# Eight more modulation tiles in the second layer's input projection, none in its output projection

**Trace summary.** The page is one execution under the profiler, slowest core; times in us unless marked ns, Lnnn a source line. Parts: engine busy times, 40 slices in busy tenths (PEclk is TensorE's granted clock), DMA queues, the critical chain, the costliest instruction groups (busy, mean ns, idle before and its releaser), DMA issues. The chain is left out here.

```text
span 2477.1 us, 37753 instructions
## 1 busy us (share of the span) xinstructions
PE 2347.7 (95%) x11671; PEld 1916.6 (77%) x11671; DVE 1916.7 (77%) x4361; ACT 1156.8 (47%) x2034; POOL 153.6 (6%) x170
## 2 busy tenths in 40 slices
PE   7998998898998999999999989899899999999997
PEld 5776466676787888888888856688788888888886
DVE  5677677856998788888888856599877777777776
ACT  5674237242186544444444435415844444444443
POOL 1000000000252000000000000014400000000000
PEclk9999989999999999999999999999999999999999
DMA  6523640654113667666666741212155555555553
GB/s 252 185 105 128 237 171 1 221 195 145 60 52 111 229 254 254 250 255 257 254 249 255 259 167 69 85 70 84 35 195 187 191 193 192 186 189 194 192 188 136
DMA packets 144614, 429.31 MB, mean 173 GB/s; under 512 B 15230, under 2 KB 21374, under 8 KB 144510
## 3 DMA queue, kind: packets, MB, share of 16 engines
q1 hardware_dynamic: 144510, 428.08, 48.7%
HBM read 426.99 MB, written 1.05 MB: 173 GB/s over the span
## 5 line engine op out<-in xcount | busy, mean ns | idle before, releaser
L3384 PE MATMUL bank<-v_parts,weighted_high 128*128 128x512 f32 x1952 | 530.1, 393 | 5.5 <-DVE weighted_low L3524 5.5
L3370 PE MATMUL bank<-h_t_parts,u_t_high 128*128 128x512 f32 x1824 | 450.5, 389 | 0.0
L3384 PEld LDWEIGHTS bank<-v_parts,weighted_high 128*128 128x128 f32 x1952 | 352.2, 189 | 69.8 <-issue 6.7
L3370 PEld LDWEIGHTS bank<-h_t_parts,u_t_high 128*128 128x128 f32 x1824 | 342.4, 188 | 71.0
L3464 ACT ACTIVATE activated<-activated 128x256 f32<-128x256 f32 x228 | 95.5, 419 | 478.0 <-DVE activated L3512 478.0
L3445 ACT ACTIVATE u_t_high<-u_ring 128x1024 fp32r<-128x1024 f32 x228 | 241.4, 1059 | 161.0 <-DMA u_ring<-in_peer_u 159.6
L3384 PE MATMUL bank<-v_parts,weighted_low 128*128 128x512 f32 x976 | 302.4, 391 | 0.0
L3499 DVE TENSOR_TENSOR u_t_low<-u_ring,u_t_high 128x1024 fp32r<-128x1024 f32 x228 | 278.7, 1222 | 27.5 <-ACT u_t_high L3445 24.1
L3506 DVE TENSOR_TENSOR v_parts<-v_ring,v_parts 128x1024 fp32r<-128x1024 f32 x242 | 294.4, 1217 | 3.3 <-ACT v_parts L3452 3.3
L3452 ACT ACTIVATE v_parts<-v_ring 128x1024 fp32r<-128x1024 f32 x242 | 255.1, 1054 | 70.9 <-PE bank L3384 70.1
L3373 PEld LDWEIGHTS bank<-h_t_parts,u_t_low 128*128 128x128 f32 x1824 | 248.8, 190 | 17.8
(11 more groups left out here) (591 smaller groups left out, 3562.8 us busy)
## 6 DMA issues: line engine op xcount, KB each, us to landing
v_ring<-in_peer_v SPq DMA_DIRECT2D x244, 512.0 KB, 3.3
u_ring<-in_peer_u SPq DMA_DIRECT2D x228, 512.0 KB, 4.5
panel<-in_l_w_in SPq DMA_DIRECT2D x15, 2048.0 KB, 8.1
late_tiles<-in_ada_w SPq DMA_DIRECT2D x54, 512.0 KB, 4.3
mod_ring<-in_ada_w SPq DMA_DIRECT2D x42, 512.0 KB, 4.6
panel<-in_peer_w_q SPq DMA_DIRECT2D x8, 2048.0 KB, 7.7
panel<-in_l_w_out SPq DMA_DIRECT2D x4, 2560.0 KB, 8.7
early_u<-in_peer_u SPq DMA_DIRECT2D x20, 512.0 KB, 3.4
```

What stands on the lines that cost most here:

```text
L3370: nc.tensor.matmul(banks[2 + k][:, :], UTH[:, k, j, :], H2[:, j, :, :].rearrange("p a s -> p (a s)"), start=(j == 0), stop=False, skip_gro ...
L3384: last = nc.tensor.matmul(banks[4 + 2 * t + half][:, :], w[:, t * P:(t + 1) * P], v[k][:, half * 512:(half + 1) * 512], start=opens and n ...
```

**Old kernel.**

- median of three runs: 2478.16 us (2474.22 to 2480.01)
- profiled execution: 2478.34 us, span 2477.1 us
- mean granted TensorE clock: 0.984
- TensorE matmuls busy: 2347.7 us (95%)
- VectorE busy: 1916.7 us (77%)
- ScalarE busy: 1156.8 us (47%)
- modulation tiles made with these instructions: 42, 1224 ns each (median)

**Computes.**

```python
# first_block: two mixing layers; the second is the odd one
h = rms_norm(x, norm_g)
c_a, c_b, c_g, d_q, d_kv, d_bg, d_g, m_q, m_g = split_cols(h @ w_in, ODD_SPLITS)
y_c = conformer_conv(c_a, c_b, ...) * silu(c_g)       # starts from c_a * sigmoid(c_b)
y_d = nsa(...) * silu(d_g)
y_m = memory_attention(m_q, ...) * silu(m_g)
x = x + concatenate([y_c, y_d, y_m]) @ w_out
# second_block: each layer scales and shifts by a modulation vector
mod = silu(c) @ ada_w[l] + ada_b[l]                   # 1024 x 6144 for each of two layers
sh1, sc1, g1, sh2, sc2, g2 = split(mod, 6)
h = rmsnorm(x, norm_mix_g[l]) * (1.0 + sc1) + sh1     # first use: the stage behind h @ w_out
```

**Change tried.** The input projection makes 44 steps (22 tiles) instead of 28 (14 tiles), all of them where the fourteen were, ahead of the product. The output projection makes none instead of 16 steps (8 tiles). SyncE's list in the input projection is in a new order: the loads of eight tiles, the fourth panel, the loads of seven tiles, the fifth panel, the loads of seven tiles, and then the other panels. The total of 42 tiles, their arithmetic and the ring are the same.

```diff
             def _(sp):
                 issue_early(sp)
-                modulation.load(sp, 28)
-                for p in range(ps[0], ps[-1] + 1):
+                modulation.load(sp, 16)
+                load_panels(sp, ps[0] + 3)
+                modulation.load(sp, 14)
+                load_panels(sp, ps[0] + 4)
+                modulation.load(sp, 14)
+                for p in range(ps[0] + 2, ps[-1] + 1):
                     load_panels(sp, p + 3)
@@ odd_input, VectorE
                 turned_dve(dve)
-                modulation.add(f, dve, 28)
+                modulation.add(f, dve, 44)
                 dve.wait_ge(acc_free["a"], evacuated(3))
                 v.tensor_tensor(flat(0, 512), flat(0, 512), flat(512, 512), ALU.mult).then_inc(glu_done, 1)
@@ odd_output
-                     at_dve={...}, mod_steps=(0, 16), plain=2)
+                     at_dve={...}, mod_steps=(0, 0), plain=2)
```

More of the change, by code:

```diff
@@ L2516, in odd_output @@
                      at_act={0: act_squares, 1: lambda act: sqrt_table(), 2: act_root, 3: act_silu},
-                     at_dve={0: dve_gated, 1: dve_mean, 2: dve_scale, 4: dve_conv}, mod_steps=(0, 16), plain=2)
+                     at_dve={0: dve_gated, 1: dve_mean, 2: dve_scale, 4: dve_conv}, mod_steps=(0, 0), plain=2)
     lru_rows = odd_output()
```

**Outcome.** The edit cost 0.83% of the run time.

The changed kernel takes 2497.26 us (median of 8 runs, 2496.1 to 2501.78), the kernel before 2478.41 us beside it (8 runs, 2473.34 to 2480.01). The ratio is 1.0083, 95% interval 1.0072 to 1.0094: 18.9 us slower. The profiled execution took 2495.54 us with a span of 2494.3 us, 17.2 us over the span before. TensorE's busy time is as it was (2348.3 us against 2347.7), and so is VectorE's (1917.6 against 1916.7). The time is idle time.

What follows compares the result with a forecast made beforehand. TensorE was taken to bound both stages. A 12.1 us stall, 2 us for panels and 2 us for restart made 16 us lost; less 6.4 us gained, about 10 us slower: 2488 us, 2483 to 2493 in 8 of 10 cases.

Steps and rivals of the forecast that it cites:

- The gain in the output projection: Second half of the output projection: 20.1 us would become 13.6 us without the eight tiles, about 6.4 us gained.
- The pace of the tiles: Input projection: eight more tiles at 1.91 us each take 15.3 us; 3.2 us was slack, 12.1 us becomes TensorE's stall.
- The panels: Input projection: two 2 MB weight panels queued between the tile loads were put at 2 us more.
- The restart: Input projection, behind the stall: TensorE restarts slowly, as in the output projection (3.8 us, not 2.0); 2 us added.
- the one in which the time is worse: Input projection: each panel holds up the tiles by its full length, giving about 2494 us.

**Why the direction was right and the size wrong.**

The prediction was slower by about 10 us, to 2488 us; the kernel became slower by 18.9 us, to 2497.3 us, outside the range of 2483 to 2493 us. Its sum was a wait of TensorE of 12.1 us for the eight tiles, 2 us for the two weight panels queued between the tiles, and 2 us for a slow restart, less 6.4 us that the output projection gives back.

**Main cause.** TensorE waits 20.4 us, where it waited not at all, for the product of the gated convolution. VectorE makes that product behind 22 modulation tiles and not behind 14, and the loads of those tiles stand in one queue with two 2 MB weight panels. With both panels queued behind all tiles, and everything else as in the change, the wait is 11.3 us and the kernel 9.1 to 10.5 us slower than before; with one panel between the tiles the wait is 16.2 us and the kernel 14.5 us slower; with both, 20.4 us and 18.4 to 18.9 us slower. So about half of the loss is the eight tiles ahead of the product, and half the two panels between them.

**The gain in the output projection was right.** It was put at 6.4 us, from TensorE's waits for the low parts of the weight slices, which VectorE made between the eight tiles. The trace after shows 6.5 us. With eight of the 22 tiles made in the input projection behind the product, and the two panels loaded behind the first fourteen, TensorE waited nowhere in that projection, and the kernel took 2476.1 us against 2481.9 us: little but the gain is left, 5.8 us.

**The pace of the tiles was right.** The fourteen tiles began 1.91 us apart, so eight more were put at 15.3 us, 12.1 us of it a stall. Without panels between them the stall was 11.3 us in one execution and 12.5 us in another.

**The panels were mis-sized: this is the step that failed.** They were put at 2 us together, with no row behind the number. They cost 9.1 us of TensorE's wait (20.4 less 11.3) and 9.3 us of time on one chip (2500.8 less 2491.5). With 9 in place of 2 the prediction's sum is 17 us, and the profiled execution became 17.2 us longer; that the two are so close is in part luck, since the wait stayed 0.8 us under such a sum and 1.6 us came in elsewhere. The two panels are 4.2 MB, and while VectorE waited for the tiles behind them the DMA moved about 400 GB/s (412 and 387 in two stretches of 5 us), so by an estimate from these rates each takes some 5.2 us by itself. From none to one to two panels between the tiles TensorE's wait grew by 5.0 and 4.1 us, so each cost most of its own transfer. The prediction named this case as the one in which the time is worse, at 2494 us, and gave it too little weight. That figure was low too: it leaves about 8 us for the two panels, and with 10.5 us the same sum is near 2496.5 us.

It could have been read from the trace of the kernel before. In its output projection SyncE issued a 2 MB panel and then a tile, and VectorE waited for this tile. First SyncE's queue, then VectorE's timeline:

```profile
435.29 0.38 SPq L283 DMA_DIRECT2D panel<-in_lru_w_in  x1
435.95 18.61 SPq L342 DMA_DIRECT2D mod_ring<-in_ada_w  x8
```

```profile
444.60 1.23 DVE L353 SCALAR_TENSOR_TENSOR mod_ring<-mod_ring,silu_c_row 128x1024 f32<-128x1024 f32 x1 [2.76 <-DMA mod_ring<-in_ada_w]
```

The tile issued at 435.95 was used at 444.60, 8.65 us later and at once when it had landed, against a median of 4.6 us from issue to landing of all tiles. It is the same tile that held TensorE up for 3.06 us in that projection. So the longest wait that the change takes away there was that of a tile behind a panel, and the change put two such pairs into a stage where the tiles stand ahead of something TensorE needs.

The page "DMA: Bandwidth & Descriptors" of the Trainium skill, section "Queues, rings and completion order", says that each DMA engine consumes the descriptors of one queue in the order of the ring. The traces agree: 8.65 us before the change, and 9.6 and 9.9 us after it, for the first tile behind a panel, against the median of 4.6 us.

**The restart was right.** TensorE's slow first matmuls behind the wait, at the lower clock, were put at 2 us; the transposes and the next 16 matmuls lost 2.2 us, 0.93 and 1.25. It did not grow with the length of the idle time: the same two groups lost 1.7, 2.7, 2.6, 2.2 and 2.6 us behind waits of 11.3, 12.5, 16.2, 20.4 and 22.9 us.

**What remains.** The sum of the parts accounts for the whole in the profiled execution (+17.7 against +17.8 us on the path from TensorE's first transposes in the input projection to those of the stage behind the output projection). The 1.6 us in it at the compression, 64 matmuls of 30 columns and what follows to their outputs, is not the stall's: this stretch took 14.3 us before, and 16.0 us both in the changed kernel and in the variant that had no stall. The same path took 227.5 us before, 221.2 us with eight tiles behind the product, 238.0 and 239.5 us with both panels behind all tiles, 241.9 us with one panel between, and 245.2 and 248.2 us in the changed kernel. In the execution of 239.5 us the compression took 17.6 us and the part behind the input projection gave back 4.5 us and not 6.5, so the profile of that execution alone would put the panels at under 6 us of the path; the two executions on one chip put them at 10.2 us, and the medians of ten at 9.3 us. The medians before and after differ by 18.9 us, 1.7 us more than the profiled executions. The stall itself differs by 2.5 us between two executions of the changed kernel (20.4 and 22.9, on two chips), so the 1.7 us may lie there; no run separates it further.

**What to carry to other kernels.**

When a load is put ahead of others on one queue, price it at its full transfer time for whatever is queued behind it, and look in the old trace for a place where the same two kinds of load already follow each other. Work that is "free" on an engine with idle time is free only behind the result that another engine waits for: the slack up to that result was 3.2 us here, while the idle time behind it took the same eight tiles whole. A ring whose user already waits for its tiles (one each 1.91 us here, where VectorE needs 1.27 us for one) has nothing in store to absorb a transfer four times its tile's size.

**What the runs showed of the hardware.**

The granted clock fell while TensorE was busy without a gap, in the second layer's input projection. In the compression, 64 matmuls of 30 columns, each with its own load of 128x128 weights, ran at a mean granted clock of 0.85 before and 0.67 after, with matmuls and weight loads (the first two busy times of a row) busy throughout:

```profile
321.70:329.90 8.20, 8.20 (x65) 8.20 (x64) 8.06 (x33) 2.88 (x5) 0.00 (x0) 0.85 0.72 257
```

```profile
343.80:354.00 10.20, 10.20 (x65) 10.20 (x63) 10.03 (x37) 2.88 (x5) 0.00 (x0) 0.67 0.58 206
```

In the variant with eight tiles behind the product the clock was 0.97 in their first 4.5 us and 0.50 in the next 5:

```profile
318.50:323.00 4.50, 4.50 (x42) 4.50 (x40) 4.43 (x24) 2.88 (x5) 0.00 (x0) 0.97 0.73 222
323.00:328.00 5.00, 5.00 (x25) 5.00 (x25) 4.89 (x13) 0.00 (x0) 0.00 (x0) 0.50 0.58 222
```

In the seven profiled executions of the five kernels these 64 matmuls took 8.45, 9.84, 9.99, 10.08, 10.11, 10.50 and 10.92 us; of the three whose clock is shown, the one with the lowest mean clock took longest. Two executions of one kernel differ too: 10.11 and 10.50 us in the changed kernel, 9.99 and 10.92 us with both panels behind all tiles. The code of this stretch is the same in all of them, so a difference of 1 us there should not be read as the effect of an edit. The 8.45 us stand in the one profile of the kernel before, and whether it always has them is open.
